# Head norm of the second attention mixer: sums as columns, reciprocals on 16 columns, spread by identity products on TensorE, the first half inside the attention loop

### What does this kernel compute?

```python
def ab_merge(o_a, o_b, g_sub, lam_init, w_out):
    B, S = o_a.shape[:2]
    o_b = rms_norm(o_b, g_sub, SUBLN_EPS) * (1.0 - lam_init)
    o = jnp.concatenate([o_a.reshape(B, S, A_W), o_b.reshape(B, S, B_W)], axis=-1).astype(w_out.dtype)
    return jnp.einsum('bse,ed->bsd', o, w_out)
```

### What was edited?

The squares are taken as each head's outputs leave PSUM. The sum over the partitions is now a product with the squares as the stationary operand and one column of ones moving, so that a chunk of 512 tokens gives 4 columns with the tokens on the partitions; root and reciprocal then act on 16 columns for 4 chunks. GpSimd multiplies the identity by each column (`diag`), and TensorE's product of ones and `diag` spreads the reciprocals over the partitions again. The 4 chunks of the first 512 tokens are worked on inside the last steps of the loop and just behind it; those of the second 512 stand between the first groups of the projection. The sample tokens of all heads are one chunk of 256 columns in the old form. The first weight unit is loaded and split inside the loop, into space that the loop has left; the second is loaded once the masks are free. The first projection group waits head by head. Its core:

```diff
-        osq = placed("osq", rest + 73728, [P, 2, 512])
-        orms = placed("orms", rest + 65536, [P, 4, 512])
+        osq = placed("osq", xn_at + 6 * 2 * NT * 4, [P, 4, NT])
+        ssq = placed("ssq", xn_at + 4 * 2 * NT * 4 + 2048, [P, 4 * NS])
+        srms = placed("srms", xn_at + 5 * 2 * NT * 4 + 2048, [P, 4 * NS])
+        diag = placed("diag", rest + 98304, [P, 8, P])
+        obstat = placed("obstat", rest + 102528, [P, 3, 32])
+        wraw0 = placed("wraw0", rest + 8192, [P, 2048])
...
+        def head_chunk(w):
+            g, hd = divmod(w, 4)
+            return g, hd, ob[:, hd, g * 512:(g + 1) * 512], xn[:, 4 + hd, :, g * 512:(g + 1) * 512]
+        def squares_of(w):
+            g, hd, _, _ = head_chunk(w)
+            return osq[:, hd, g * 512:(g + 1) * 512], 2 * hd + g + 1
+        def spread_bank(w):
+            return 1 + w % 3
+        def raw_of(n, slot):
+            return wraw0[:] if isinstance(n, int) and n == 0 else wraw[:, slot]
...
+                if step == UNITS - 1:
+                    unit_low(dve, 0, 0, ws[0])
+                if step == UNITS:
+                    head_recip(dve, 0)
+        def unit_high(act, n, slot, dst):
+            act.wait_ge(unit_loaded[slot], raw_count(n, slot))
+            act.activation(dst[:, 0], raw_of(n, slot), ACT.Copy).then_inc(unit_hi, 1)
+        def unit_low(dve, n, slot, dst):
+            dve.wait_ge(unit_hi, n + 1)
+            dve.tensor_tensor(dst[:, 1], raw_of(n, slot), dst[:, 0].bitcast(F32), ALU.subtract).then_inc(unit_lo, 1)
+        def head_recip(dve, g):
+            dve.wait_ge(head_roots, g + 1)
+            dve.reciprocal(obstat[:, 1, 16 * g:16 * g + 16], obstat[:, 0, 16 * g:16 * g + 16]).then_inc(head_recips, 1)
+        def head_scale(dve, w):
+            _, _, src, _ = head_chunk(w)
+            dve.wait_ge(head_spread, w + 1)
+            dve.scalar_tensor_tensor(src, src, small[:, 7:8], ps[:, spread_bank(w)], ALU.mult, ALU.mult).then_inc(head_scaled, 1)
+        def head_low(dve, w):
+            _, _, src, o = head_chunk(w)
+            dve.wait_ge(attn_hi, w + 2)
+            dve.tensor_tensor(o[:, 1], src, o[:, 0].bitcast(F32), ALU.subtract).then_inc(attn_lo, 1)
+        def head_high(act, w):
+            _, _, src, o = head_chunk(w)
+            act.wait_ge(head_scaled, w + 1)
+            act.activation(o[:, 0], src, ACT.Copy).then_inc(attn_hi, 1)
+        def head_root(act, g):
+            act.wait_ge(head_squares_summed, g + 1)
+            act.activation(obstat[:, 0, 16 * g:16 * g + 16], ps[:, 0, 16 * g:16 * g + 16], ACT.Sqrt, bias=small[:, 9:10],
+                           scale=1.0 / P).then_inc(head_roots, 1)
+        def head_sums(pe, w):
+            src, ready = squares_of(w)
+            pe.wait_ge(head_squares_ready, ready)
+            for t in range(4):
+                q_ = pe.matmul(ps[:, 0, 4 * w + t:4 * w + t + 1], src[:, t * P:(t + 1) * P], ones[:, 0:1], start=True, stop=True)
+            if w % 4 == 3:
+                q_.then_inc(head_squares_summed, 1)
+        def head_broadcast(pe, w):
+            pe.wait_ge(head_diags, w + 1)
+            if w == 2:
+                pe.wait_ge(sample_root, 1)
+            if w >= 3:
+                pe.wait_ge(head_scaled, w - 2)
+            for t in range(4):
+                q_ = pe.matmul(ps[:, spread_bank(w), t * P:(t + 1) * P], ones[:], diag[:, 4 * (w % 2) + t], start=True, stop=True)
+            q_.then_inc(head_spread, 1)
...
+                if mix:
+                    act.activation(osq[:, j, g * 512:(g + 1) * 512], ps[:, 6 + g], ACT.Square).then_inc(head_squares_ready, 1)
                 dst = ob[:, j, g * 512:(g + 1) * 512] if mix else xn[:, j, 0, g * 512:(g + 1) * 512]
                 act.activation(dst, ps[:, 6 + g], ACT.Copy).then_inc(outputs_hi, 1)
...
+                if step == 60:
+                    act.wait_ge(dec_stored, 2 * DB)
+                    act.wait_ge(scores_done, 56)
+                    act.activation(ssq[:], osam[:, 1].rearrange("p j n -> p (j n)"), ACT.Square).then_inc(sample_squares_ready, 1)
+                if step == 62:
+                    unit_high(act, 0, 0, ws[0])
+            out(7, 0)
+            gather(61)
+            head_root(act, 0)
+            gather(62)
+            act.wait_ge(sample_squares_summed, 1)
+            act.activation(srms[:], ps[:, 3, 0:256], ACT.Sqrt, bias=small[:, 9:10], scale=1.0 / P).then_inc(sample_root, 1)
+            gather(63)
+            act.activation(xn[:, 0:4, 0, S:NT], osam[:, 0], ACT.Copy).then_inc(attn_hi, 1)
+            for w in range(2):
+                head_high(act, w)
+            out(7, 1)
+            for w in range(2, 4):
+                head_high(act, w)
...
+                if step == UNITS:
+                    pe.wait_ge(scores_masked, 2 * UNITS)
+                    for w in range(3):
+                        head_sums(pe, w)
...
+                if step == UNITS:
+                    pe.wait_ge(sample_squares_ready, 1)
+                    pe.matmul(ps[:, 3, 0:256], ones[:], ssq[:], start=True, stop=True).then_inc(sample_squares_summed, 1)
+                    head_sums(pe, 3)
+                if step >= UNITS + 2:
+                    head_broadcast(pe, step - UNITS - 2)
                 if 0 <= step - VALUE_LAG < UNITS:
                     values(step - VALUE_LAG)
+            for w in range(2, 4):
+                head_broadcast(pe, w)
...
-            sp.wait_ge(values_done, UNITS)
...
             def load(kind, layer, b, n, slot):
                 if not (isinstance(n, int) and n < 2):
                     sp.wait_ge(unit_lo, n - 1)
                 k = {"down": 2, "pool": 8}.get(kind, 8)
-                sp.dma_start(wraw[:, slot].rearrange("p (k n) -> p k n", k=k), unit_src(kind, layer, b)).then_inc(unit_loaded[slot], 16)
-            for u in range(4):
+                sp.dma_start(raw_of(n, slot).rearrange("p (k n) -> p k n", k=k), unit_src(kind, layer, b)).then_inc(unit_loaded[slot], 16)
+            sp.wait_ge(probs_turned, group_number[("qk", 7, 3)] + 1)
+            sp.wait_ge(values_done, UNITS - 8)
+            load("out", 0, 0, 0, 0)
+            sp.wait_ge(scores_masked, 2 * UNITS)
+            load("out", 0, 1, 1, 1)
+            sp.wait_ge(values_done, UNITS)
+            for u in range(2, 4):
...
+            for w in range(8):
+                pool.wait_ge(head_recips, w // 4 + 1)
+                if w >= 2:
+                    pool.wait_ge(head_spread, w - 1)
+                for t in range(4):
+                    r = pool.tensor_tensor(diag[:, 4 * (w % 2) + t], ident[:],
+                                           obstat[:, 1, 4 * w + t:4 * w + t + 1].to_broadcast([P, P]), ALU.mult)
+                r.then_inc(head_diags, 1)
...
-            for w in range(14):
-                if w < 12:
-                    if w >= 2:
-                        act.wait_ge(head_squares_summed, w - 1)
-                    src, n, _ = b_chunk(w)
-                    act.wait_ge(outputs_hi, 16)
-                    act.activation(osq[:, w % 2, 0:n], src, ACT.Square).then_inc(head_squares_ready, 1)
-                if 1 <= w < 13:
-                    src, n, _ = b_chunk(w - 1)
-                    act.wait_ge(head_squares_summed, w)
-                    if w >= 5:
-                        act.wait_ge(head_scaled, w - 4)
-                    act.activation(orms[:, (w - 1) % 4, 0:n], ps[:, (w - 1) % 2, 0:n], ACT.Sqrt, bias=small[:, 9:10],
-                                   scale=1.0 / P).then_inc(head_roots, 1)
-                if w >= 2:
-                    src, n, t0 = b_chunk(w - 2)
-                    act.wait_ge(head_scaled, w - 1)
-                    act.activation(xn[:, 4 + (w - 2) % 4, 0, t0:t0 + n], src, ACT.Copy).then_inc(attn_hi, 1)
-                if w in (5, 9):
-                    hi(w // 4 - 1, w // 4 - 1, ws[w // 4 - 1])
+                unit_high(act, n, slot, dst)
+            hi(1, 1, ws[1])
+            head_root(act, 1)
+            hi(2, 0, ws[2])
+            for w in range(4, 7):
+                head_high(act, w)
+            hi(3, 1, wo3)
+            head_high(act, 7)
+            act.wait_ge(sample_scaled, 1)
+            act.activation(xn[:, 4:8, 0, S:NT], osam[:, 1], ACT.Copy).then_inc(attn_hi, 1)
...
+            for w in range(5):
+                if w < 4:
+                    head_scale(dve, w)
+                if w:
+                    head_low(dve, w - 1)
...
-            for w in range(13):
-                if w < 12:
-                    src, n, _ = b_chunk(w)
-                    root = orms[:, w % 4, 0:n]
-                    dve.wait_ge(head_roots, w + 1)
-                    dve.reciprocal(root, root).then_inc(head_recips, 1)
-                    dve.wait_ge(head_recips, w + 1)
-                    stt(src, src, small[:, 7:8], root, ALU.mult, ALU.mult).then_inc(head_scaled, 1)
-                if w >= 1:
-                    src, n, t0 = b_chunk(w - 1)
-                    dve.wait_ge(attn_hi, w + 1)
```

(120 more changed lines are left out.)

### What does the profiler show before the change?

One profiled execution on the slowest core, in us unless ns is written; L12 is line 12 of the kernel. 1 busy time (PEld: TensorE's weight loads), 2 busy tenths in 40 slices (PEclk: granted clock), 3 DMA queues, 4 the chain that ended last, 5 costly groups with the idle time before them and its releaser, 6 DMA issues.

```text
span 2707.3 us, 39748 instructions
## 1 busy us (share of the span) xinstructions
PE 2498.4 (92%) x16133; PEld 2284.4 (84%) x16133; DVE 1108.1 (41%) x2265; ACT 684.5 (25%) x1196; POOL 178.7 (7%) x201
## 2 busy tenths in 40 slices
PE   3999978988885998999999999989899999999997
PEld 2887856655563998999999999988899999999996
DVE  5312035555677552333333333347333333333324
ACT  5212123345564231111111111144211111111112
POOL 0011100034431000000000000030000000000000
PEclk7999999999997999999999999998999999999998
DMA  2322259954552111111111111111011111111101
GB/s 99 139 80 73 111 218 354 373 181 140 171 169 87 58 32 47 36 42 46 46 46 47 47 47 47 32 44 32 32 47 48 47 48 47 48 47 47 48 9 66
DMA packets 119982, 228.74 MB, mean 84 GB/s; under 512 B 6755, under 2 KB 82836, under 8 KB 117275
## 3 DMA queue, kind: packets, MB, share of 16 engines
q1 hardware_dynamic: 114307, 179.75, 19.5%
q0 software_dynamic: 5536, 46.96, 4.9%
HBM read 208.80 MB, written 51.41 MB: 96 GB/s over the span
## 4 chain that ended last, share of the span: by engine, by line
PE 82%; DVE 7%; issue 7%; ACT 3%; DMA 1%; POOL 0%; SPq 0%; DVEq 0%; ACTq 0%
PE ps L1622 70%; PE ps L649 2%; PE ps L665 2%; PE ps L684 2%; PE ps L1684 2%; PE ps L1698 1%; ACT dkT L990 1%; DVE orms L1435 1%; DVE ws L1381 1%; PE ps L1886 1%; DVE dse L1347 1%; PE ps L1708 1%; POOL sm L905 0%; DVE pT L531 0%; ACT dse L1006 0%
## 5 line engine op out<-in xcount | busy, mean ns | idle before, releaser
L1622 PE MATMUL ps<-xn,ws 128*128 128x384 f32 (+1 forms) x6768 | 1126.7, 327 | 29.7 <-DVE ws L1381 24.8
L1622 PEld LDWEIGHTS ps<-xn,ws 128*128 128x128 f32 x6768 | 1120.4, 189 | 34.2 <-issue 22.0
L1622 PE MATMUL ps<-hh,ws 128*128 128x384 f32 (+1 forms) x3168 | 538.4, 330 | 8.7 <-issue 8.7
L1622 PEld LDWEIGHTS ps<-hh,ws 128*128 128x128 f32 x3168 | 532.4, 190 | 9.2 <-issue 9.2
L1469 DVE TENSOR_TENSOR act_h<-act_s,ps 128x384 f32<-128x384 f32 x132 | 70.3, 532 | 872.1 <-ACT act_s L1085 872.1
L1085 ACT ACTIVATE act_s<-ps 128x384 f32<-128x384 f32 x132 | 62.6, 474 | 1230.9 <-PE ps L1622 1120.9
L1456 DVE TENSOR_TENSOR x<-ps,x 128x384 f32<-128x384 f32 (+1 forms) x552 | 284.9, 532 | 208.2 <-PE ps L1622 206.5
L1622 PE MATMUL ps<-wp,xn 128*128 128x512 f32 (+1 forms) x1296 | 296.7, 391 | 19.0 <-DVE xn L1271 19.0
L1622 PEld LDWEIGHTS ps<-wp,xn 128*128 128x128 f32 (+1 forms) x1296 | 237.0, 183 | 78.9 <-issue 19.7
L1381 DVE TENSOR_TENSOR ws<-wraw,ws 128x2048 fp32r<-128x2048 f32 x69 | 157.3, 2283 | 9.6 <-ACT ws L1035 9.6
L1035 ACT ACTIVATE ws<-wraw 128x2048 fp32r<-128x2048 f32 x69 | 129.5, 1904 | 44.7 <-PE ps L1622 44.7
(11 more groups left out here) (196 smaller groups left out, 1647.2 us busy)
## 6 DMA issues: line engine op xcount, KB each, us to landing
wraw<-w_gate SPq DMA_DIRECT2D x22, 1024.0 KB, 5.5
wraw<-w_up SPq DMA_DIRECT2D x22, 1024.0 KB, 5.4
wraw<-w_down SPq DMA_DIRECT2D x22, 1024.0 KB, 4.9
kraw<-cache_win_k_a SPq DMA_DIRECT2D x8, 2048.0 KB, 11.3
vraw<-cache_win_v_a SPq DMA_DIRECT2D x8, 2048.0 KB, 9.6
kraw<-cache_k_b SPq DMA_DIRECT2D x64, 256.0 KB, 4.1
vraw<-cache_v_b SPq DMA_DIRECT2D x64, 256.0 KB, 6.5
o_wk_s<-cache_win_k_a POOLq DMA_DIRECT2D x8, 2032.0 KB, 8.8
```

The costliest lines, as they stand in the source:

```text
L1622: r = mm(out, w(a), m(b_), start=(i == 0 and q_ == 0), stop=(i == n - 1 and q_ == 2))
```

### What were the times without the change?

| quantity | before |
|---|---|
| time, median of 3 runs (lowest to highest) | 2707.15 us (2706.76 to 2712.82) |
| the profiled execution: its time, its span | 2709.23 us, 2707.3 us |
| PE (TensorE) busy over the span | 2498.4 us, 92% |
| DVE (VectorE) busy | 1108.1 us, 41% |
| ACT (ScalarE) busy | 684.5 us, 25% |
| POOL (GpSimd) busy | 178.7 us, 7% |
| chain of waits that ended last, by engine | PE 82%, DVE 7%, issue 7%, ACT 3% |
| of it, DVE reciprocals of the head norm (`orms`, L1435) | 1% |
| PE weight load of a 128x128 f32 tile (L665) | 144 ns mean |
| end of the last masking in the attention loop | 830.5 us |
| split of one weight unit: ACT `hi`, DVE `lo` | 1.9 us, 2.28 us |
| ACT table load for the root, at 841.51 us | 1.28 us |

### What did the forecast say?

The prediction took VectorE to bound the kernel where the change acts. A gap of 45.6 us less added costs of 4.5, 1.5, 2.5 and 2.4 gave about 34.5 us saved: 2673 us, range 2667 to 2685 us.

### What happened to the run time?

| | before | after |
|---|---|---|
| time, median of 12 runs (lowest to highest) | 2708.27 us (2704.00 to 2712.82) | 2704.17 us (2696.54 to 2708.36) |
| the profiled execution: its time, its span | 2709.23 us, 2707.3 us | 2704.19 us, 2702.0 us |

The account below looks back on a forecast made before the run.

Parts of the forecast that it names:

- behind it TensorE is full: Behind the ninth projection group: TensorE has no gaps, so all of the 45.6 us gap lies on the path to the end.
- The gap to be won: Between attention loop and ninth projection group: 45.6 of 79.0 us are a gap, since eight groups fed without one take 33.4.
- 45.6 - 4.5 - 1.5 - 2.5 - 2.4: Gap less later loop end, first group's stall, column sums and spreads: about 34.5 us saved.
- The attention loop's end: Loop's tail: weight split ahead of the last softmax weights, and waiting sums and spreads, move the end 4.5 us to 844.
- The stall of the first group: First projection group: it stalls some 1.5 us for its heads, as spread columns need GpSimd.
- sixteen sums: On TensorE between the projection groups: sixteen column sums cost 2.5 us, estimated from 144 ns of weight load each.
- four spreads: On TensorE between the projection groups: four spreads of the reciprocals cost 2.4 us.
- Keeps TensorE at its full clock: Between loop and ninth group: the change avoids the half clock TensorE was granted in the second half of that stretch.
- GpSimd's price: Diagonal products on GpSimd for the spreads: about 1.7 us for four of 128x128, estimated from 1.90 us for 1024 elements.
- the slow case: Loop's tail and groups: far dearer GpSimd products stall TensorE over 6 us per spread, about 2716 us; slower by over 0.3%: 0.02.

### Why was the prediction wrong?

The forecast was 34 us saved; the medians differ by 4.1 us.

- **Main cause: the layout of TensorE's code, which the forecast did not have.** The forecast counted only what happens up to the ninth group of the projection and took everything behind it as a constant, "for behind it TensorE is full". That step failed. The change put 211 more instructions ahead of the FFN loops, so that the jump back to the top of layer 0's loop lands 10 instructions ahead of the border of a 256-instruction block. At each of four jumps 8 to 10 blocks are loaded again and TensorE runs dry twice, 11.1 us in all; with the lower clock behind it, the stretch from the loop's first product to the last products behind it takes 740.0 us in place of 720.2. With 20 instructions that do nothing added ahead of it, the changed kernel took 2683.25 us (0.9909 of the kernel before, interval 0.9886 to 0.9932) and the stretch 719.8 us. With 211 added to the kernel before, its stretch took 741.1 us. So the loss does not need the head norm's change at all: it goes with the position of the code, and between the changed kernel and the same one shifted by 20 instructions lie 20.9 us.
- **The gap to be won was read rightly.** The forecast put 45.6 us between the attention loop's end at 839.5 us and a ninth group at 918.47 us, most of it held by eight reciprocals of 3.37 us. After the change the ninth group starts 26.9 us earlier, 25.2 us of that by the change; the other 1.74 us are chance, for the two profiled executions differed by them before the change could act. The forecast's terms, 45.6 - 4.5 - 1.5 - 2.5 - 2.4, give 34.7 us. The miss of 9.5 us lies in two of its terms.
- **The attention loop's end: 9.9 us later, not 4.5.** The last values ended at 847.7 us with a masking that began 1.74 us earlier. The forecast laid its 4.5 us on the split of the weight unit ahead of the last softmax weights and on sums and spreads waiting there, and had no term for the time that these take TensorE itself. With the split moved behind the loop, in a single execution, the tail was no shorter (18.9 us from the first column sum, as in the changed kernel). TensorE's added products there (column sums 4.33 and 1.71 us, the samples' sum 1.06 us, two spreads of 1.06 us) hold it for 8.4 us from start to start, and it waits 1.34 us for the last masking ahead of the first of them. The old products there took 10.5 us without a pause, as long as before with 1.8 us of pauses: the granted clock was 0.50, the level of 1.2 GHz, from 830 to 840 us. With one column sum in place of four for each head, also a single execution, the tail took 15.0 us in place of 17.2.
- **Between the loop and the ninth group: 43.9 us, not 39.8.** The stall of the first group (1.5 us forecast) did not come; but the third and fourth spread stand ahead of it (1.7 us), sixteen sums took 3.5 us and not 2.5, four spreads 3.2 us and not 2.4, and the second group took 5.8 us to the next start where a group at full clock takes 4.25, since TensorE's granted clock fell to 0.65 in 856 to 860 us, right behind the sixteen column sums. "Keeps TensorE at its full clock" was too much.
- **GpSimd's price, the ground for the slow case, was right in size.** The estimate was 1.7 us for four diagonal products; eight took 2.91 us while VectorE stood idle, and four took 1.66 to 3.09 us while VectorE worked beside them. They held TensorE nowhere in the changed kernel.

### What carries over to other kernels?

A local gain has to be looked for in the rows right behind the change and again at the end; where they differ, compare the long loops turn by turn. Any edit that changes an engine's instruction count moves every later loop of that engine against the fetch blocks, and for the loop of 1,794 instructions here this was worth 20 us of 2700, most of what the change itself gained. Spells named "issue" behind a loop's jump, and a changed packet count of the instruction queue, are the sign; a few idle instructions ahead of the loop are the test, and can be the remedy too: 20 of them took 20.9 us off the changed kernel here. They are not free where the engine has no slack, as 211 of them in the kernel before, which held TensorE for 22.65 us, show.

### What did the runs show of the hardware?

Whether code was loaded again went with how far into a 256-instruction block the jump that closes the loop stands. The positions rest on the one border read from the changed kernel; the packets are those of the instruction queue in each turn's window. "Changed + 20" is the changed kernel with 20 instructions that only wait added ahead of the prompt attention, and so on. From "before" to "changed + 45" the code has moved by 256 instructions, and the pattern is the same.

| jump back, instructions behind a border | kernel, layer | turns that loaded code again | idle in such a turn | layer 0's stretch |
|---|---|---|---|---|
| 11 | changed + 20, layer 0 | 0 of 4 | none | 719.8 us |
| 11 | changed + 20, first unit split late | 0 of 4 | none | 718.8 us |
| 11 | changed + 20, one column sum | 1 of 4 | 1.60 us | 720.2 us |
| 36 | before, layer 0 | 1 of 4 | 0.76 us | 720.2 us |
| 36 | changed + 45, layer 0 | 1 of 4 | 0.58 us | 719.3 us |
| 66 | changed + 75, layer 0 | 3 of 4 | 0.62 to 0.85 us | 723.0 us |
| 247 | changed, layer 0 | 4 of 4 | 2.5 to 3.0 us, in two spells | 740.0 us |
| 247 | before + 211, layer 0 | 4 of 4 | 2.7 to 3.2 us, in two spells | 741.1 us |

In layer 1 of the kernel before (jump at 185) all four turns showed a spell, 0.62 to 1.11 us. In layer 0 a jump is followed by 8 to 10 packets or by none. That fits a prefetch which runs past the jump and pushes out the loop's first block unless the jump comes soon enough after a border, and a second, longer wait if the next border follows before the block behind it is there; this mechanism is argued from the pattern, not shown, and why the same position sometimes loads again and sometimes not stays open. The Trainium skill ("Runtime: NRT & Kernel Launch", section "Instruction fetch mechanics") says that prefetch is purely sequential, which fits but which no run here shows by itself, and that a taken branch whose target is not in the current window of two pages forces a fetch. With 20 instructions added, a loop of 1,794 instructions made its four jumps back without one instruction packet, so here the measurement decides: that much code stayed on TensorE through all its turns.

An instruction that only waits for two values long reached cost TensorE 107 ns in a row of 211 (22.65 us) and 105 ns in a row of 75 (7.89 us). What made TensorE's clock fall around the head norm stays open. In the changed kernel the granted clock went to 0.50 about 1.2 us into the first twelve column sums, with 20 idle instructions added ahead only behind them, and to 0.65 in 856 to 860 us right behind the sixteen; but it also went to 0.50 where only one column product per head was left in the tail. What it cost can be read: the first twelve sums took 4.33 us where it fell early, and 2.84 us where it fell late.
